# Retention head 3's norm and transposes placed under the first mLSTM head's prompt stage

## The edit

The rest of retention head 3 is spread further. Its transposes of groups 0 and 1, and the copies into rT, move from the end of stage a of mLSTM head 0 into stage b; the norm of tiles 8 to 11 moves to the end of stage b; group 2 is transposed in stage a of mLSTM head 1. For all retention heads group 2 is transposed in stage a of the head after next (at the second piece), no longer at the end of the next head's stage b. gate_mscan waits for less, and a new gate_mrest holds VectorE and ScalarE in stage a of mLSTM head 1. For this the scan state Cst of the mLSTM goes to a place behind mos2, Cbf changes its place in its pool, and hac moves by 8 columns.

```diff
             with ExitStack() as pm:
                 sTb = [sb("m_sT%d" % i, [128, 2, 512], BF16, pm) for i in range(2)]
+                Cbf = sb("m_Cbf", [128, 8, 2, 130], BF16, pm)
                 nd = [sb("m_nd%d" % i, [128, 2, 260], F32, pm) for i in range(2)]
                 rec = [sb("m_rec%d" % i, [128, 2, 2], F32, pm) for i in range(2)]
-                Cst = [sb("m_Cst%d" % i, [128, 2, 130], F32, pm) for i in range(2)]
                 Cpr = [sb("m_Cpr%d" % i, [128, 2, 130], F32, pm) for i in range(2)]
-                Cbf = sb("m_Cbf", [128, 8, 2, 130], BF16, pm)
                 Cpb = sb("m_Cpb", [128, 2, 2, 130], BF16, pm)
                 mbn = sb("m_bn", [128, NT, 6], F32, pm)
...
         sTm = xflat[:, 10752:11520].bitcast(BF16)
 
-        hac = xflat[:, 5648:7184].rearrange("p (t n) -> p t n", t=NT)
+        Cst = [xflat[:, 5136 + i * 260:5396 + i * 260].rearrange("p (d n) -> p d n", d=2) for i in range(2)]
+        hac = xflat[:, 5656:7192].rearrange("p (t n) -> p t n", t=NT)
         qmT2 = xflat[:, 0:512].bitcast(BF16)
         wv2 = xflat[:, 3072:4112].bitcast(BF16).rearrange("p (t d n) -> p t d n", t=8, d=2)
...
         T_ORDER = []
         for h in H4:
-            old = [('r', h - 1, q) for q in G3] if h > 0 else []
-            T_ORDER += old[0:1] + [('qk', h, 0), ('qk', h, 1)] + old[1:2] + [('qk', h, 2)] + old[2:3]
-        T_ORDER += [('r', 3, q) for q in G3]
+            T_ORDER += [('r', h - 2, 2)] if h > 1 else []
+            T_ORDER += [('r', h - 1, 0)] if h > 0 else []
+            T_ORDER += [('qk', h, 0), ('qk', h, 1)]
+            T_ORDER += [('r', h - 1, 1)] if h > 0 else []
+            T_ORDER += [('qk', h, 2)]
         for h in H4:
-            old = [('hm', h - 1, u) for u in range(2)] if h > 0 else []
-            T_ORDER += [('k', h, 0)] + old[0:1] + [('k', h, 1)] + old[1:2]
+            T_ORDER += [('r', 2 + h, 2)] if h < 2 else []
+            T_ORDER += [('k', h, 0)]
+            T_ORDER += [('hm', h - 1, 0)] if h > 0 else [('r', 3, 0), ('r', 3, 1)]
+            T_ORDER += [('k', h, 1)]
+            T_ORDER += [('hm', h - 1, 1)] if h > 0 else []
         T_ORDER += [('hm', 3, 0), ('hm', 3, 1)]
         T_NO = {k: i for i, k in enumerate(T_ORDER)}
...
         def gate_mscan(e):
 
+            e.wait_ge(*o_ps.after(('r', 3, 11)))
+            e.wait_ge(*r_ready.after((2, 2)))
+
+        def gate_mrest(e):
+
             e.wait_ge(*r_ready.end())
             e.wait_ge(*t_done.after(('r', 3, 2)))
+            e.wait_ge(*osr_out[0].end())
+            e.wait_ge(*osr_out[1].end())
 
         def gate_merge(e):
...
                         pe_ret_vg(e, h, 2 * p + j - 1)
                     at = 3 * p + j
+                    if h > 1 and at == 1:
+                        pe_ret_r(e, h - 2, 2)
                     if h > 0:
                         pe_ret_rest(e, h - 1, at)
...
             pe_ret_t(e, h, 2)
             pe_ret_kv(e, h, 3)
-            if h > 0:
-                pe_ret_rest(e, h - 1, 13)
 
 
...
             dc, g = DG[k]
             w = slot(('upA', dc // 2))[:, dc % 2 * 2048:dc % 2 * 2048 + 1024].rearrange("p (k n) -> p k n", k=8)
-            if k == 0:
-                e.wait_ge(*t_done.after(('r', 3, 2)))
+            if k < 3:
+                e.wait_ge(*t_done.after(('r', 3, g)))
             bank = pe_proj(e, 'r', k)
             for kc in range(8):
...
                 for w in range(3):
                     pe_m_x(e, h, c, w)
+                    if h < 2 and at == 0:
+                        pe_ret_r(e, 2 + h, 2)
                     pe_ret_rest(e, 3, at) if h == 0 else pe_m_rest(e, h - 1, at)
                     at += 1
...
                         pe_ret_rest(e, 3, at) if h == 0 else pe_m_rest(e, h - 1, at)
                         at += 1
-            if h == 0:
-                for at in (11, 12, 13):
-                    pe_ret_rest(e, 3, at)
 
         def pe_m_b(e, h):
...
             pe_m_sc(e, h, 0)
             pe_m_cl(e, h, 0)
+            if h == 0:
+                pe_ret_r(e, 3, 0)
             pe_m_x(e, h, 1, 3)
             pe_m_sc(e, h, 1)
...
             pe_m_vo(e, h, 5)
             pe_m_cl(e, h, 2)
+            if h == 0:
+                pe_ret_r(e, 3, 1)
             pe_early_r(e, 2 * h)
             pe_early_g(e, 2 * h + 1)
...
         def dve_m_a(e, h):
 
+            if h == 1:
+                gate_mrest(e)
             dve_m_conv(e, h, 0, 0)
             if h > 0:
...
             else:
                 dve_ret_rest(e, 3, 8)
-                dve_ret_rest(e, 3, 9)
 
         def dve_early(e, k):
...
             dve_m_s(e, h, 1)
             dve_m_conv(e, h, 1, 3)
+            if h == 0:
+                dve_ret_rest(e, 3, 9)
             dve_m_wv(e, h, 5)
             dve_m_s(e, h, 2)
...
         def act_m_a(e, h):
             act_m_mid(e, h, 0, 0)
-            if h == 0:
-                act_ret_r(e, 2, 2)
-            elif h > 1:
+            if h < 2:
+                act_ret_r(e, 2 + h, 2)
+                if h == 1:
+                    gate_mrest(e)
+            else:
                 act_m_rest(e, h - 2, 14)
             act_m_mos(e, h, 0)
...
             act_m_silu(e, h, 1, 2)
             act_rest(e, h, 8)
-            if h == 0:
-                act_ret_r(e, 3, 0)
-                act_ret_r(e, 3, 1)
-                act_ret_rest(e, 3, 9)
-                act_ret_r(e, 3, 2)
-            else:
+            if h > 0:
                 act_rest(e, h, 9)
 
...
             act_m_t(e, h, 0)
             act_early(e, 2 * h)
+            if h == 0:
+                act_ret_r(e, 3, 0)
             act_m_cbf(e, h, 1)
             act_m_mid(e, h, 1, 3)
...
             act_m_mos(e, h, 5)
             act_m_silu(e, h, 1, 3)
+            if h == 0:
+                act_ret_r(e, 3, 1)
             act_early(e, 2 * h + 1)
             if h > 0:
...
             act_m_cbf(e, h, 3)
             act_m_t(e, h, 1)
+            if h == 0:
+                act_ret_rest(e, 3, 9)
             if h > 0:
                 act_rest(e, h, 13)
```

## The computation

```python
r = _head_norm(r_outs[0] + r_outs[1], p['ret_gn']) * jax.nn.silu(rg.astype(f32))   # 4 heads of 256
ret_branch = r.astype(dt) @ p['w_ret_up']
qk = jax.nn.silu(_short_conv(jnp.concatenate([mq, mk], axis=-1), p['conv_w'], p['conv_b']))
...
h, (cf, nf, mfin) = _mlstm_dir(...)                # per direction, chunk of 128, 4 heads of 128
...
hm = jax.nn.sigmoid(mo.astype(f32)).reshape(B, L, H_M, DH_M) * (m_outs[0] + m_outs[1])
m_branch = _head_norm(hm, p['m_gn']).astype(dt) @ p['w_m_up']
gates = jax.nn.sigmoid(bg.astype(f32)).reshape(B, L, N_DIR, D_MODEL)
merged = gates[:, :, 0] * ret_branch.astype(f32) + gates[:, :, 1] * m_branch.astype(f32)
```

## Where the time went without the edit

| what | value |
| --- | --- |
| time, median of 3 (range) | 1403.4 us (1403.35 to 1404.75) |
| profiled execution, its own time | 1406.49 us |
| profiled execution, span of the slowest core (all cores) | 1405.0 us (1399.9 to 1405.0) |
| busy over the span: TensorE, VectorE, ScalarE, GpSimd | 87%, 42%, 37%, 7% |
| granted TensorE clock, mean of the span | 0.955 of full speed |
| 348 to 420 us (retention): TensorE busy, clock | 70.25 of 72 us, 1.00 |
| 644 to 661 us (between stages a and b of mLSTM head 0): TensorE busy, clock | 3.18 of 17 us, 0.60 |
| 661 to 680 us (stage b of mLSTM head 0): TensorE busy, clock | 17.90 of 19 us, 0.91 |

### One profiled run, no edit

One profiled execution on the slowest core, in us unless ns is written; L12 is line 12 of the kernel. 1 busy time (PEld: TensorE's weight loads), 2 busy tenths in 40 slices (PEclk: granted clock), 3 DMA queues, 4 the chain that ended last, 5 costly groups with the idle time before them and its releaser, 6 DMA issues.

```text
span 1405.0 us, 21033 instructions; the slowest of 8 cores (1399.9 to 1405.0 us)
## 1 busy us (share of the span) xinstructions
PE 1218.7 (87%) x6889; PEld 622.8 (44%) x7009; DVE 585.3 (42%) x1297; ACT 521.6 (37%) x1045; POOL 94.6 (7%) x129
## 2 busy tenths in 40 slices
PE   1688999999998889884767777899989999999994
PEld 0233444444445555563534443344434444444442
DVE  2243112113255756663756575533672122111155
ACT  2453111111156666575555655421373111110022
POOL 1000000000000032122010000100000000000000
PEclk9999999999999999997977889999999999999997
DMA  9924995566246212430110101374130433122313
GB/s 172 199 73 71 165 158 80 83 98 109 39 97 182 53 36 49 83 61 20 35 38 10 38 24 28 61 202 95 31 61 1 81 70 60 22 42 43 61 53 127
DMA packets 20602, 105.63 MB, mean 75 GB/s; under 512 B 2066, under 2 KB 8466, under 8 KB 11922
## 3 DMA queue, kind: packets, MB, share of 16 engines
q0 software_dynamic: 11664, 77.63, 31.6%
q1 hardware_dynamic: 8834, 26.66, 5.5%
HBM read 161.98 MB, written 15.74 MB: 126 GB/s over the span
## 4 chain that ended last, share of the span: by engine, by line
PE 70%; DVE 11%; issue 7%; ACT 6%; DMA 4%; POOL 1%; DVEq 1%; ACTq 0%; another core or an unknown queue 0%; POOLq 0%
PE P L539 16%; PE P L545 15%; PE P L565 14%; PE P L995 7%; PE P L595 3%; DMA sb_adas<-w_ada 3%; PE P L582 2%; PE P L805 2%; PE P L1020 2%; PE P L833 1%; DVE sb_acc L1086 1%; ACT sb_xT L1865 1%; DMA sb_adal<-w_ada 1%; ACT sb_uT L1737 1%; PE P L823 1%
## 5 line engine op out<-in xcount | busy, mean ns | idle before, releaser
L539 PE MATMUL P<-sb_uT,sb_ring 128*128 128x512 bf16 x1028 | 251.1, 384 | 19.7 <-ACT sb_uT L1737 15.7
L545 PE MATMUL P<-sb_uT,sb_ring 128*128 128x512 bf16 x1037 | 249.3, 381 | 1.0
L1127 DVE TENSOR_TENSOR sb_hT<-sb_sa,P 128x512 bf16<-128x512 f32 x132 | 90.7, 687 | 363.2 <-PE P L545 338.4
L565 PE MATMUL P<-sb_hT,sb_ring 128*128 128x512 bf16 x1033 | 228.0, 379 | 1.2
L1765 ACT ACTIVATE sb_sa<-P 128x512 f32<-128x512 f32 x132 | 78.6, 596 | 337.1 <-PE P L539 337.0
L539 PEld LDWEIGHTS P<-sb_uT,sb_ring 128*128 128x128 bf16 x1056 | 103.2, 99 | 144.2 <-issue 25.6
L545 PEld LDWEIGHTS P<-sb_uT,sb_ring 128*128 128x128 bf16 x1056 | 104.0, 98 | 126.5 <-issue 3.5
L565 PEld LDWEIGHTS P<-sb_hT,sb_ring 128*128 128x128 bf16 x1056 | 103.0, 98 | 125.0 <-issue 2.3
L1719 ACT ACTIVATE sb_sq<-sb_xT 128x512 f32<-128x512 f32 x96 | 57.4, 623 | 167.7 <-DVE sb_xT L1134 72.2
L1134 DVE SCALAR_TENSOR_TENSOR sb_xT<-P,sb_modG,sb_xT 128x512 f32<-128x512 f32 x48 | 36.0, 751 | 138.7 <-PE P L565 138.7
L595 PE MATMUL P<-sb_ring,sb_uT 128*128 128x512 bf16 x362 | 88.7, 385 | 1.3 <-issue 0.2
(11 more groups left out here) (239 smaller groups left out, 1389.8 us busy)
## 6 DMA issues: line engine op xcount, KB each, us to landing
sb_ring<-w_ffn POOLq DMA_DIRECT2D x22, 1024.0 KB, 9.4
sb_adal<-w_ada POOLq DMA_DIRECT2D x14, 1024.0 KB, 13.6
sb_ring<-w_ffn POOLq DMA_DIRECT2D x16, 704.0 KB, 6.5
x_spill<-sb_xT SPq DMA_DIRECT2D x3, 2048.0 KB, 8.5
sb_xT<-x_spill SPq DMA_DIRECT2D x3, 2048.0 KB, 22.5
y<-sb_xT SPq DMA_DIRECT2D x6, 1024.0 KB, 3.9
sb_adas<-w_ada POOLq DMA_DIRECT2D x4, 1024.0 KB, 26.6
sb_xT<-x POOLq DMA_DIRECT2D x2, 2048.0 KB, 61.9
```

Source lines behind the costliest of these rows:

```text
L539: ins = e.matmul(out=P[pi][:], lhsT=v[:, kc, 0, q * 128:(q + 1) * 128], rhs=uT[:, kc, g_slice(g)], start=(kc == 0), stop=(kc == 7))
L545: ins = e.matmul(out=P[pi + 1][:], lhsT=v[:, kc, 1, q * 128:(q + 1) * 128], rhs=uT[:, kc, g_slice(g)], start=(kc == 0), stop=(kc == 7))
L565: ins = e.matmul(out=P[4 + k % 2][:], lhsT=v[:, f, :], rhs=hT[n][f][:, g_slice(g)], start=(f == 0), stop=(f == 21))
L1127: e.tensor_tensor(out=hT[n][2 * i + q][:, g_slice(g)], in0=sa[n][k % 2][:], in1=P[2 * (k % 2) + 1][:], op=ALU.mult).then_inc(*h_ready[n].a ...
```

## A guess before measuring

The prediction took TensorE's waits for GpSimd's gate product, behind ScalarE's norm, as the cost to remove: 7 to 8 us net at the boundaries and about 10 at the handover, summed to 18 us, giving 1385.5 us, range 1379 to 1394.

## Measured

New time over old: 0.9885, so faster.

| | before | after |
| --- | --- | --- |
| time, median (range) | 1403.61 us (1403.35 to 1404.75) | 1388.0 us (1387.01 to 1388.88) |
| ratio after / before | | 0.9885, 95% interval 0.9869 to 0.9902 |
| spans of the eight cores in the profiled execution | 1399.9 to 1405.0 us | 1382.0 to 1385.6 us |
| TensorE busy, granted clock (mean of the span, slowest core) | 87%, 0.955 | 89%, 0.958 |

One of the four executions of the changed kernel ran with four cores at a lower clock than usual (1452.61 us); the median of 1388.0 us counts it, that of the other three is 1387.12 us, and such executions are left out of the ratios and ranges here and of all times of the experiments. The kernel is 1.15% faster, which is 16.1 us of 1403.61 (15.6 us by the two medians of the table).

A forecast was written before the change was run, and what follows sets the result against it.

The forecast's parts named there:

- That the waits go at the boundaries: Retention head boundaries: some 3.8 us of next-head qk and vg projections cover the third-group waits, so 8.4 us should go.
- The clock lost after them adds perhaps 1, and ScalarE and VectorE take some 2 back: 7 to 8 us net: Boundaries: from 8.4 us of waits, plus perhaps 1 for clock, less some 2 for engines with less slack.
- 15.3 - 2 - 2.4 - 1, about 10 us: Handover: earlier first state matmul, less two transpose groups with evictions, the returning gate-product wait and the eviction behind it.
- the order of events: Handover: norm until 649.6, then convolution, SiLU, key copy, first state matmul; later a gate-product wait of 2 to 3 us.
- forecast 15.3: mLSTM head 0: first state matmul at about 653.8 instead of 669.13, a gain of 15.3 us.
- the forecast allowed 4.2: ScalarE's norm of tiles 4 to 7 ends at 649.6; first state matmul follows at about 653.8.
- forecast 5.4 (2 + 2.4 + 1): After the first state matmul: 2 us for two transpose groups and evictions, 2.4 for the gate-product wait, 1 for its eviction.
- The way it could have gone wrong: New gate before mLSTM head 1 holds projection banks and head 0's scan some 20 us: about 1407 us; slower 0.03.

## Review

### Why the prediction was right, and where its parts were wrong

Two places matter. A boundary is the passage from one retention head to the next (the last of the three leads into the first mLSTM head), where TensorE waited 2.8 us for the transposes of the older head's third group of tiles. The handover is the passage from the latent stage of the first mLSTM head to its prompt stage, where TensorE waited 4.44, 4.37 and 6.13 us for the transposes of retention head 3.

The main cause of the measured gain of 16.1 us (ratio 0.9885): TensorE no longer stands still at the boundaries for GpSimd's gate product of that third group. Moving only these transposes behind the first projections of the next head, with the handover left as it was, gave 13.1 us (ratio 0.9907, 0.9887 to 0.9926); the new handover alone gave 5.2 us (0.9963, 0.9950 to 0.9976). The forecast of 1385.5 us had 7 to 8 us for the first and 10 us for the second (17 to 18 us, of which it took the upper end). It was close to the measured time because two errors of opposite sign nearly cancelled. That the waits would go, and in what order the new ones would come, was foreseen; that the sum came out was luck.

Gains up to a point inside the kernel are those of the median of the eight cores, one profiled execution of each kernel.

**That the waits go at the boundaries: right.** The forecast said that 3.8 us of projections cover the three waits of 2.8 us. Between retention heads the trace after shows no wait in front of these transposes; at the third boundary, into the first mLSTM head, only one projection of 1.33 us stands in front, and 1.6 us of wait remained.

**"The clock lost after them adds perhaps 1, and ScalarE and VectorE take some 2 back: 7 to 8 us net": this step failed.** The boundaries brought 11.7 us up to the start of the prompt stage of mLSTM head 0. The waits account for 8.3 - 1.6 = 6.7 us. The clock accounts for 3.0: with the waits left in and filled with useless matmuls, the work behind them came that much earlier, and the first projection behind the first wait took 1.91 us instead of 2.87. Some 1.3 us came from the transposes themselves, 0.44 us at each boundary, which now run where TensorE waits for VectorE anyway (0.35 us with them, 0.80 us without). Together that is 11.0 of 11.7; the rest is not assigned. The 2 us that ScalarE and VectorE were to take back do not show: the parts found add up to less than the gain, not to more. The 3.0 us are shown in the stretch alone. The time of the whole kernel with the waits filled was 1406.23 and 1406.59 us beside 1405.25, no gain: in the two executions the slowest core was 7.0 and 5.7 us behind the median core (3.7 us in the kernel before), for a reason that is open.

**The handover, "15.3 - 2 - 2.4 - 1, about 10 us": the order of events was right, and one term was missing.** It was foreseen that the first state matmul would wait for the key copy behind ScalarE's norm, and that the wait for the last gate product would come back one head later. Up to the first state matmul the handover gave 14.0 us (26.0 of both parts less 12.0 of the boundaries), forecast 15.3. Of the difference, 0.9 us are ScalarE's chain: from the end of its norm to the state matmul 5.1 us passed (635.37 to 640.51), and the forecast allowed 4.2. From there to the first output matmul 8.8 us were lost, forecast 5.4 (2 + 2.4 + 1). The missing term is the clock again: behind the new waits of 4.68 and 3.34 us the granted clock was 0.50 and 0.57, and projections of 1.9 us took 3.62 and 3.46 us. With both waits filled with useless matmuls this loss was 5.0 us, near the forecast 5.4, and the kernel took 1385.5 us (median of four; ratio 0.9862 beside 0.9885). So of the handover's shortfall, 4.8 us (10 - 5.2), 3.9 are half-clock work behind waits; 1.3 were lost ahead of the first state matmul (15.3 - 14.0), and 0.4 came back (5.4 - 5.0). The slow stretches of the handover before (a projection of 3.19 us, recorded with 7 of its 8 matmuls, right behind the 6.13 us wait) were counted, in effect, as gone for good; they came back behind new waits.

The Trainium skill, page "TensorE: Matmul & The Clock Gate", section "HAM oscillation — how this bites in real kernels", states that a wait for data can let the array fall to its lower clock, so that the next piece of work starts at 1.2 GHz. The traces here agree (0.50 over the 4.5 us behind a 4.68 us wait), and the filled waits show it as a cause.

**The way it could have gone wrong: real and small.** The forecast named the new gate in front of mLSTM head 1 as the way to end slower, if it held the work there for some 20 us. VectorE stood still there for 6.04 us, about 4 of them for the gate itself, until the copy of the last group into rT was done and not the gate product alone. With the second wait filled, a wait of 1.27 us for VectorE's scan appeared on TensorE, so part of that gate lies close behind.

**Not explained.** The two parts alone add up to 18.3 us, both together gave 16.1, and the intervals allow that. In the trace the two new waits took 0.8 us more of TensorE's time with both parts in place than with the handover alone, at the same lengths; what sets how soon the clock comes back is open. The profiled cores lie 17 to 18 us below before at the median, the ratio says 16.1 us with an interval from 13.8 to 18.4; the profiled execution of the kernel before, 1406.49 us, was itself slower than that kernel's other four (1403.35 to 1404.75).

### What to carry to other kernels

A wait of TensorE costs its length and what the clock takes behind it. Price the projections behind each wait in the trace at their own durations: here removing the first two waits of 2.8 us gave 4.9 and 3.4 us, each time with 0.44 us for the transposes behind them, and a 4.7 us wait was followed by a projection at twice its time. A rearrangement that turns one long stall into shorter ones may therefore keep the clock cost (here 3.9 us behind two waits); covering each short stall fully, as between the retention heads, pays more than its length. Moving small work (here 0.44 us of transposes) into a place where the engine waits anyway is free. And where the slowest core sets the time, look at all cores before a change of 3 us is called without effect.

### What was not expected of the hardware

Useless matmuls made a kernel faster: 35 matmuls of 512 columns in two waits (7.9 us of extra TensorE time) brought the first output matmul of mLSTM head 0 3.9 us forward, on all eight cores alike. And waits of the same length did not cost the same on all cores. In the kernel before, the wait between retention heads 2 and 3 was 2.78 or 2.79 us on all eight. On two cores the projection behind it took 3.41 and 3.43 us (granted clock 0.76 from 568 to 575 us) and the head 48.3 us; on the other six it took 1.91 us and the head 46.7 us. The two were the slowest cores of that execution, 1405.0 and 1403.9 us, so this loss stands in the kernel's time.
